# LayerNorm sums moved from TensorE to GpSimd, a fourth row buffer for the convolution and a slack rule in TensorE's order, in a four-layer diffusion backbone on eight cores

## The edit

- Unit S runs twice per convolution tile in place of eight times. ScalarE squares y in fp32, and GpSimd adds y ("ya") and its squares ("qa") over four chunks each, 12 additions per tile, in fp32 pieces that lie in the tile's part of H, which is dead from unit A's last read until the LayerNorm's output; the fourth writes bf16 for TensorE. The two PSUM banks are taken at the third index (chunk 3) and not at chunk 0. VectorE's copies to bf16 ("By") fall away, with their buffers.
- The freed space becomes a fourth row buffer G4.
- Three of the 41 RMSNorms (the first context tile, the first latent tile, the last tile of the last one) go without GpSimd: ScalarE squares to bf16 and TensorE sums eight chunks.
- In the planner TensorE first looks for a unit whose inputs have been there for a while (SLACK, per stream), and only then for any that is ready; the table's durations change a little, the three engines beside TensorE prefer units that free a bank when two or fewer are free, and a few set-up transfers move.

```diff
+def by_ones(l, nrm, ti):
+    return (l, nrm, ti) in ((0, 0, CTX), (0, 0, 0), (DEPTH, 0, 3))
...
-        s["S"].append(("S",) + x)
+        if x[2] % 4 == 3:
+            s["S"].append(("S",) + x)
...
+BQ_AFTER = {2: 1, 3: 2, 4: 3, 5: 3, 6: 5, 7: 6}
+NG = 4
...
+SCARCE = 2
+SLACK = {"mod": 6.0, "B": 2.5, "st": 1.0, "proj": 0.5, "sc": 0.3, "pv": 0.4, "rp": 0.3}
...
-                for k, q in heads[e].items():
+                for k, q, slack in [(k, q, True) for k, q in heads[e].items() if e == "PE"] + [(k, q, False) for k, q in heads[e].items()]:
...
+                    if slack and t + SLACK.get(k, 0.5) > now:
                         continue
...
+                    if len(free_banks) <= SCARCE and any(g[0] == "bank" for g in gives.get((e, u), ())):
+                        key -= 3.0
...
-    G4 = [ac("g4_%d" % i, [128, 4, 540], BF16) for i in range(3)]
-    YBF = [ac("ybf%d" % i, [128, 512], BF16) for i in range(2)]
-    YSQ = [ac("ysq%d" % i, [128, 512], BF16) for i in range(2)]
+    G4 = [ac("g4_%d" % i, [128, 4, 540], BF16) for i in range(NG)]
...
-                    e.wait_ge(pool_ad, NTH[("ad", l, nrm, ti, 5)])
-                    for c in (6, 7):
-                        mm = e.matmul(ps[0][:, 0:n], ONES[:, :], H[:, c, t0:t0 + n], start=c == 6, stop=c == 7)
+                    if by_ones(l, nrm, ti):
+                        e.wait_ge(act["sq"], NTH[("sq", l, nrm, ti, 7)])
+                        for c in range(8):
+                            mm = e.matmul(ps[0][:, 0:n], ONES[:, :], H[:, c, t0:t0 + n], start=c == 0, stop=c == 7)
+                    else:
...
-                    e.wait_ge(dve["By"], dwk(u) + 1)
-                    e.matmul(b0[:, 0:n], ONES[:, :], YBF[dwk(u) % 2][:, 0:n], start=c == 0, stop=c == 7)
-                    e.wait_ge(act["Bq"], dwk(u) + 1)
-                    e.matmul(b1[:, 0:n], ONES[:, :], YSQ[dwk(u) % 2][:, 0:n], start=c == 0, stop=c == 7).then_inc(pe["S"], 1)
+                    e.wait_ge(pool_ya, NTH[("ya",) + u[1:]])
+                    e.matmul(b0[:, 0:n], ONES[:, :], H[:, 6, t0:t0 + n], start=c == 3, stop=c == 7)
+                    e.wait_ge(pool_qa, NTH[("qa",) + u[1:]])
+                    e.matmul(b1[:, 0:n], ONES[:, :], H[:, 7, t0:t0 + n], start=c == 3, stop=c == 7).then_inc(pe["S"], 1)
...
-                    e.tensor_copy(YBF[m % 2][:, 0:n], YB[:, c, 0:n]).then_inc(dve["By"], 1)
...
+                elif k in ("ya", "qa"):
...
+                    first = halves(c - 1) if k == "ya" and c % 4 == 1 else piece(total, ti)
+                    second = halves(c) if k == "ya" else piece(2, ti)
+                    out = piece(total, ti) if c % 4 < 3 else H[:, 6 + total, t0:t0 + n].rearrange("p (a b) -> p a b", a=2)
...
+                    e.tensor_tensor(out, first, second, ALU.add).then_inc(done, 1)
```

More of the change, by code:

```diff
@@ L266, in sided @@
     act = {k: [] for k in ("head", "s1", "sq", "st", "nm", "sc", "rc", "V", "fold", "Ag", "Bi", "Bq", "lnm", "lnr", "lnp")}
-    dve = {k: [] for k in ("s1", "s2", "mod", "ab", "nm", "fo", "K", "Q", "rp", "U", "bd", "mk", "dn", "fi", "O", "A", "w4", "By", "lnv", "lnp", "C")}
-    pool = {k: [] for k in ("consts", "taps", "ad", "nm")}
+    dve = {k: [] for k in ("s1", "s2", "mod", "ab", "nm", "fo", "K", "Q", "rp", "U", "bd", "mk", "dn", "fi", "O", "A", "w4", "lnv", "lnp", "C")}
+    pool = {k: [] for k in ("consts", "taps", "ad", "ya", "qa", "nm")}
     sp = {k: [] for k in ("x", "pwf", "rope", "zero", "A", "ld", "fo")}
@@ L277, in sided @@
         act["sq"] += [("sq",) + n + (c,) for c in range(8)]
-        pool["ad"] += [("ad",) + n + (k,) for k in range(6)]
+        if not by_ones(*n):
+            pool["ad"] += [("ad",) + n + (k,) for k in range(6)]
         for c in range(8):
@@ L298, in sided @@
         act["lnp"].append(("lnp",) + x)
-        dve["By"].append(("By",) + x)
+        if x[2] % 4:
+            pool["ya"].append(("ya",) + x)
+            pool["qa"].append(("qa",) + x)
         dve["lnp"].append(("lnp",) + x)
@@ L388, in needs @@
         elif k == "st":
-            out.append(("POOL", ("ad",) + u[1:] + (5,)))
+            out.append(("ACT", ("sq",) + u[1:] + (7,)) if by_ones(*u[1:]) else ("POOL", ("ad",) + u[1:] + (5,)))
         elif k == "K":
@@ L417, in needs @@
         elif k == "S":
-            out += [("DVE", ("By",) + u[1:]), ("ACT", ("Bq",) + u[1:])]
+            out += [("POOL", ("ya",) + u[1:]), ("POOL", ("qa",) + u[1:])]
         elif k == "C":
@@ L430, in needs @@
             out.append(resid(*u[1:]))
-            if u[4] in SQ_AFTER:
+            if u[4] in SQ_AFTER and not by_ones(*u[1:4]):
                 out.append(("POOL", ("ad",) + u[1:4] + (SQ_AFTER[u[4]],)))
@@ L453, in needs @@
         elif k == "Bq":
-            out.append(("ACT", ("Bi",) + u[1:]))
+            out += [("ACT", ("Bi",) + u[1:]), ("PE", ("A", l, u[2], 7))]
+            if u[3] in BQ_AFTER:
+                out.append(("POOL", ("qa", l, u[2], BQ_AFTER[u[3]])))
         elif k == "lnm":
@@ L509, in needs @@
                 out.append(("PE", ("B",) + CONV[dwk(u) - 3]))
-        elif k == "By":
-            out.append(("ACT", ("Bi",) + u[1:]))
         elif k == "lnv":
@@ L515, in needs @@
             out.append(("ACT", ("lnr",) + u[1:3]))
-        if k == "By" and dwk(u) >= 2:
-            out.append(("PE", ("S",) + CONV[dwk(u) - 2]))
     elif eng == "POOL":
@@ L520, in needs @@
             out.append(("ACT", ("sq",) + u[1:4] + (AD_AFTER[u[4]],)))
+        elif k in ("ya", "qa"):
+            out += [("ACT", ("Bi" if k == "ya" else "Bq",) + u[1:]), ("PE", ("A", l, u[2], 7))]
+            if u[3] == 7:
+                out.append(("PE", ("S", l, u[2], 3)))
         elif k == "nm":
@@ L527, in needs @@
         elif k == "taps":
-            out.append(("PE", ("sc", 0, 0, 0)))
+            out.append(("SP", ("zero",)))
     elif eng == "SP":
@@ L544, in needs @@
             out += [("SP", ("A", l, right(l, u[2]), u[3])), ("SP", ("zero",))]
-            if dwk(u) >= 3:
-                out.append(("PE", ("B",) + CONV[dwk(u) - 3]))
+            if dwk(u) >= NG:
+                out.append(("PE", ("B",) + CONV[dwk(u) - NG]))
         elif k == "fo":
             out.append(("DVE", u))
-    if k == "Bq" and dwk(u) >= 2:
-        out.append(("PE", ("S",) + CONV[dwk(u) - 2]))
     return out
@@ L560, in banks_of @@
     k = u[0]
-    if k == "rp" or (k in ("pv", "S") and u[3] > 0):
+    if k == "rp" or (k == "pv" and u[3] > 0) or (k == "S" and u[3] == 7):
         return 0
@@ L597 @@
               "Bq": 0.63, "lnm": 0.6, "lnr": 1.3, "lnp": 0.82},
-      "DVE": {"s1": 0.7, "s2": 0.75, "mod": 0.17, "ab": 0.5, "nm": 0.75, "fo": 0.75, "K": 1.4, "Q": 1.4, "rp": 0.7, "U": 0.7, "bd": 0.7, "mk": 0.74,
-              "dn": 0.7, "fi": 0.7, "O": 0.75, "A": 0.7, "w4": 1.25, "By": 0.45, "lnv": 2.1, "lnp": 1.4, "C": 0.75},
-      "POOL": {"nm": 1.31, "ad": 1.31, "load": 0.85, "consts": 3.0, "taps": 1.7},
[3 rows of a table added]
       "SP": {"x": 0.4, "pwf": 0.4, "rope": 0.8, "zero": 9.0, "A": 0.4, "ld": 1.5, "fo": 0.4}}
-DMA = {"x": 8.4, "pwf": 1.1, "rope": 2.1, "zero": 1.0, "A": 0.6, "ld": 2.3, "fo": 2.1, "load": 7.2, "consts": 3.0, "taps": 0.9}
-LANDS = 1.6
-SMALL = {"s1", "s2", "K", "Q", "V", "O", "st", "nm", "sq", "ad", "Ag", "A", "B", "S", "C", "lnp"}
+DMA = {"x": 8.4, "pwf": 1.1, "rope": 2.1, "zero": 1.0, "A": 0.6, "ld": 2.3, "fo": 2.1, "load": 7.0, "consts": 3.0, "taps": 0.9}
+LANDS = {"SP": 1.6, "POOL": 2.8}
+SMALL = {"s1", "s2", "K", "Q", "V", "O", "st", "nm", "sq", "ad", "Ag", "A", "B", "S", "C", "lnp", "ya", "qa"}
 TABLE_OF = {"st": 1, "sc": 1, "rc": 1, "lnr": 1, "Ag": 2, "lnp": 3}
 SIGNAL = 0.2
+SCARCE = 2
+SLACK = {"mod": 6.0, "B": 2.5, "st": 1.0, "proj": 0.5, "sc": 0.3, "pv": 0.4, "rp": 0.3}
 LATER = {("DVE", "w4"): 1.5, ("DVE", "lnp"): 1.0, ("DVE", "nm"): 0.5, ("ACT", "sq"): 0.5, ("ACT", "lnp"): 0.3}
@@ L621, in duration @@
     us = US[eng][u[0]]
+    if u[0] == "st" and eng == "PE" and by_ones(*u[1:]):
+        us = 1.8
     if u[0] in SMALL and tile_of(u) == CTX:
@@ L686, in __init__ @@
                             n_ev += 1
-                            events.append((max(moved + LANDS, now), n_ev) + q.popleft()[1])
+                            what = q.popleft()[1]
+                            events.append((max(moved + LANDS[what[0]], now), n_ev) + what)
             moved = now
@@ L712, in __init__ @@
                     if t is None:
+                        continue
+                    if slack and t + SLACK.get(k, 0.5) > now:
                         continue
@@ L843, in build @@
     DWT = fix("DWT", [128, 512], BF16)
-    ZED = fix("ZED", [128, 32], BF16)
     ar0 = fix.o
@@ L937, in build @@
         act = {k: sem("act_" + k) for k in ("s1", "sq", "stl", "st", "nm", "sc", "rcl", "rc", "V", "fold", "Ag", "Bi", "Bq", "lnm", "lnl", "lnr", "lnp")}
-        dve = {k: sem("dve_" + k) for k in ("s1", "s2", "mod", "ab", "nm", "K", "Q", "rp", "U", "bd", "mk", "dn", "fi", "O", "A", "w4", "By",
```

(76 more changed lines are left out.)

## The program it belongs to

```python
def rms_norm(z, g):
    zf = zf * lax.rsqrt(jnp.mean(zf * zf, axis=-1, keepdims=True) + NORM_EPS)
    return (zf * g.astype(jnp.float32)).astype(z.dtype)

def conformer_conv(h, w_pw1, w_dw, b_dw, ln_g, ln_b, w_pw2):
    a1, a2 = jnp.split(h @ w_pw1, 2, axis=-1)
    g = a1 * jax.nn.sigmoid(a2)
    y = lax.conv_general_dilated(g, ...) + b_dw      # depthwise, 31 taps, over the sequence
    mu = jnp.mean(yf, axis=-1, keepdims=True)        # over the 1024 channels
    var = jnp.mean(jnp.square(yf - mu), axis=-1, keepdims=True)
    yf = (yf - mu) * lax.rsqrt(var + NORM_EPS) * ln_g + ln_b
    return (yf * jax.nn.sigmoid(yf)) @ w_pw2

def reference(...):
    for l in range(DEPTH):
        hx = modulate(rms_norm(x, norm1_g[l]), sh1, sc1)
        out_x = even_mixer(hx, ...) if l % 2 == 0 else conformer_conv(hx, ...)
        x = x + g1 * out_x
        x = x + g2 * (square(relu(modulate(rms_norm(x, norm2_g[l]), sh2, sc2) @ mlp_w1[l])) @ mlp_w2[l])
    return rms_norm(x, final_g)
```

## Where the time went without the edit

| | before |
|---|---|
| median of three runs | 3185.23 us |
| the profiled execution's own time | 3175.18 us |
| its span in the trace, slowest core | 3173.7 us (3156.9 to 3173.7 over the cores) |
| TensorE busy | 2964.4 us (93%) |
| VectorE busy | 2002.5 us (63%) |
| ScalarE busy | 1199.1 us (38%) |
| GpSimd busy | 454.1 us (14%) |
| mean granted TensorE clock, cores | 0.978 to 0.982 |
| chain that ended last, by engine | PE 72%, DMA 11%, DVE 6%, issue 4%, ACT 3%, POOL 2% |

### One profiled run, no edit

How to read it: one execution, slowest core, us unless ns; L and a number is a source line. 1 busy time by engine, 2 the same in 40 slices (tenths; PEclk the granted TensorE clock), 3 DMA queues, 4 the chain that set the end, 5 groups by cost and what they waited for, 6 DMA issues and landing times.

```text
span 3173.7 us, 53165 instructions; the slowest of 8 cores (3156.9 to 3173.7 us)
## 1 busy us (share of the span) xinstructions
PE 2964.4 (93%) x17914; PEld 1381.2 (44%) x17914; DVE 2002.5 (63%) x2992; ACT 1199.1 (38%) x1906; POOL 454.1 (14%) x412
## 2 busy tenths in 40 slices
PE   2889999999999889999999889999999989999996
PEld 1333455544543444454454333444444434444442
DVE  1746765666664768566668657655666557866667
ACT  3636621111554655111117547211116555511113
POOL 2302200000220303100004003100003011200004
PEclk9989999999999999999999999999999999999998
DMA  9680177311224676841131120575122476133112
GB/s 171 118 118 16 28 107 111 49 27 27 55 55 118 95 140 94 121 76 27 27 54 21 21 47 1 93 117 84 27 40 38 112 137 126 14 54 54 27 27 106
DMA packets 210979, 220.84 MB, mean 70 GB/s; under 512 B 13088, under 2 KB 183584, under 8 KB 210720
## 3 DMA queue, kind: packets, MB, share of 16 engines
q0 software_dynamic: 143136, 147.97, 31.6%
q1 hardware_dynamic: 67584, 69.47, 8.4%
HBM read 347.96 MB, written 17.40 MB: 115 GB/s over the span
## 4 chain that ended last, share of the span: by engine, by line
PE 72%; DMA 11%; DVE 6%; issue 4%; ACT 3%; POOL 2%; SPq 1%; DVEq 0%; ACTq 0%; POOLq 0%
PE ps L1004 26%; PE ps L996 25%; DMA wr<-w_mod 6%; PE ps L1123 4%; PE ps L1114 3%; PE ps L1133 2%; PE ps L1150 2%; DMA g<-gscratch 2%; DMA gscratch<-gst 2%; PE ps L1025 2%; PE ps L1046 2%; DVE TMP L1339 1%; POOL HF L1497 1%; PE ps L1082 1%; PE ps L1009 1%
## 5 line engine op out<-in xcount | busy, mean ns | idle before, releaser
L1004 PE MATMUL ps<-hid,wr 128*128 128x512 bf16 (+1 forms) x4608 | 983.1, 370 | 17.4 <-DVE hid L1298 15.7
L996 PE MATMUL ps<-H,wr 128*128 128x512 bf16 (+1 forms) x4608 | 969.4, 367 | 2.7 <-DVE X L1304 1.3
L1304 DVE SCALAR_TENSOR_TENSOR X<-ps,MODV,X 128x512 f32<-128x512 f32 (+1 forms) x1152 | 799.0, 717 | 108.1 <-PE ps L1004 50.4
L1175 ACT ACTIVATE RB<-ps 128x512 f32<-128x512 f32 (+1 forms) x576 | 329.1, 572 | 1315.9 <-PE ps L996 1294.1
L1298 DVE TENSOR_TENSOR hid<-RB 128x512 bf16<-128x512 f32 (+1 forms) x576 | 400.3, 698 | 534.1 <-ACT RB L1175 528.7
L1004 PEld LDWEIGHTS ps<-hid,wr 128*128 128x128 bf16 x4608 | 448.8, 98 | 515.0 <-issue 42.8
L996 PEld LDWEIGHTS ps<-H,wr 128*128 128x128 bf16 x4608 | 448.6, 98 | 490.6 <-issue 8.5
L1497 POOL TENSOR_TENSOR HF<-HF 128x512 f32<-128x512 f32 (+1 forms) x164 | 213.7, 1303 | 558.5 <-ACT HF L1182 548.5
L1123 PE MATMUL ps<-H,wr 128*128 128x512 bf16 (+1 forms) x1152 | 245.2, 369 | 2.3 <-ACT H L1209 1.9
L1339 DVE SCALAR_TENSOR_TENSOR TMP<-X,AB,RST 128x512 f32<-128x512 f32 (+1 forms) x296 | 227.9, 803 | 26.2 <-ACT RST L1198 19.9
L1182 ACT ACTIVATE HF<-X 128x512 f32<-128x512 f32 (+1 forms) x328 | 188.1, 598 | 143.0 <-DVE X L1312 45.1
(11 more groups left out here) (99 smaller groups left out, 1825.5 us busy)
## 6 DMA issues: line engine op xcount, KB each, us to landing
wr<-w POOLq DMA_DIRECT2D x64, 1024.0 KB, 10.2
wr<-w_mod POOLq DMA_DIRECT2D x48, 1024.0 KB, 9.0
g<-gscratch SPq DMA_DIRECT2D x256, 135.0 KB, 3.3
wh<-pw POOLq DMA_DIRECT2D x22, 512.0 KB, 6.2
X<-xT SPq DMA_DIRECT2D x4, 2048.0 KB, 11.4
wr<-pw POOLq DMA_DIRECT2D x8, 1024.0 KB, 8.7
gscratch<-gst SPq DMA_DIRECT2D x64, 128.0 KB, 1.8
outT<-outb SPq DMA_DIRECT2D x16, 512.0 KB, 2.9
```

The costliest lines, as they stand in the source:

```text
L996: mm = e.matmul(ps[0][:, 0:n], w[:, c, hc * 128:(hc + 1) * 128], H[:, c, t0:t0 + n], start=c == 0, stop=c == 7)
L1004: mm = e.matmul(ps[0][:, 0:n], w[:, c, oc * 128:(oc + 1) * 128], HID[i % 2][:, c, 0:n], start=c == 0, stop=c == 3)
L1175: e.activation(RB[r][:, 0:n], PS[PLAN.bank[u][0]][:, 0:n], AF.Relu).then_inc(act["s1"], 1)
L1304: e.scalar_tensor_tensor(x, PS[PLAN.bank[u][0]][:, 0:n], gate(l, 1, oc, s), x, ALU.mult, ALU.add).then_inc(dve["s2"], 1)
```

## Forecast, written ahead of the run

The prediction took TensorE to bound the kernel. Fewer matmuls 19, row waits 16, RMSNorm waits 15, modulation weights 8 and clock 8, less 11 for GpSimd's additions, made 55 us: 3130 us, 8 times in 10 between 3085 and 3180.

## Measured

Change in run time: -1.1%.

| | before | after |
|---|---|---|
| median of all runs | 3186.0 us | 3152.76 us |
| median of the undisturbed runs | 3185.23 us | 3149.70 us |
| ratio of the undisturbed runs | | 0.9893 (95%: 0.9871 to 0.9915) |
| span of core 7 in the trace | 3173.7 us | 3146.0 us |
| mean granted TensorE clock, core 7 | 0.979 | 0.978 |

The kernel is 1.1% faster: 33 us by the medians of all runs, 35.5 us by those of the undisturbed ones, where 55 us were forecast.

What follows compares the result with a forecast made beforehand.

Steps and rivals of the forecast that it cites:

- TensorE bounds the kernel, and 90 matmuls fewer are worth 19 us: LayerNorm sums: 108 matmuls go, 22 us; three norms summed by TensorE alone add 18, about 3 us; net 19 us.
- The fourth buffer and slack take half of the row waits: Convolution: fourth row buffer and 2.5 us of slack take about half of TensorE's 32.6 us of row waits, 16 us.
- GpSimd's additions cost 11 us: LayerNorm sums: 108 GpSimd additions, 140 us more, chain behind each tile's last chunk and share the weight-load queue; 11 us back.
- Slack takes 8 us of the waits for modulation weights inside the MLPs: MLPs: slack of 6 us takes the part inside them of 46.6 us of waits for modulation weights, some 8 us.
- Slack and the three norms without GpSimd take 15 us of the waits before the RMSNorm sums: RMSNorm sums: slack and three norms without GpSimd take about 15 us of TensorE's 37.8 us of waits for GpSimd's additions.
- 8 us of clock: TensorE: a fuller engine may be granted more clock, some 8 us.
- VectorE's copies of y to bf16 were off the path: LayerNorm sums: VectorE's copies were taken to be off the path, with no gain counted for dropping them.

## Review

### Why the sum came out at some 35 us and not at 55

The main cause of the outcome is the slack rule in TensorE's planned order (TensorE first takes work whose inputs have been there for a while). With it taken out of the changed kernel the time was 3199.9 us, 50 us more and slower than before the change; added alone to the kernel before, it gave 3143.2 us, 38 us less than the kernel before beside it (3181.5 us). Moving LayerNorm's sums to GpSimd took part of that back: with the additions cut to 16 of 512 columns and every engine's order kept, the kernel took 3123.4 us, 26 us less than as changed (3149.7 us).

From run to run the change divides so: the slack rule alone 38 us less; with the rest of the change but neither the moved sums nor the fourth buffer 3124.4 us, another 19 us less; with the sums moved 3138.6 us, 14 us more; with the fourth buffer too 3149.7 us, 11 us more. The last step is between two groups of runs and not clear of noise by the ratios to the kernel before (0.987 and 0.9893). The forecast, as near as its terms can be matched, was 32 us less for the slack (rows 16, modulation weights 8, clock 8), 15 us for the RMSNorm's waits and 8 us for the sums (19 less 11 for the additions). So the moved sums are where it failed: they lost 14 us where 8 were to be won. That the slack came near its size is in part luck: with the rule alone the waits for modulation weights fell by 22 us where 8 were forecast, and other waits rose by 18 us that were not. Term by term:

- *TensorE bounds the kernel, and 90 matmuls fewer are worth 19 us.* The count was right; what it is worth in time was not shown. On core 7 the span fell by 27.7 us at the same sum of TensorE's waits (197.0 us before, 197.3 us after), and its busy time by 28.3 us. But with the slack rule alone and every matmul kept the busy time fell by 24.4 us too (2964.4 to 2940.0), so that the fall does not price the matmuls. The work was also bought with waits: with the sums back on TensorE and three row buffers, the slack rule kept, the waits were 159.5 us, and the 108 matmuls more did not make it slower than the kernel with short additions (3124.4 and 3123.4 us).
- *The fourth buffer and slack take half of the row waits (TensorE waiting for the convolution's shifted rows), 16 us.* This step failed. They went from 32.6 to 34.4 us. Slack alone did halve them, to 16.2 us in the kernel before with the rule added; GpSimd's additions doubled them again: 34.4 us in the changed kernel, 18.6 us with the additions cut short. The fourth buffer has no part in it: with the plan for three buffers, row waits were 35.8 us with three and 36.7 us with four, at 3138.6 us and 3134.6 to 3136.8 us.
- *GpSimd's additions cost 11 us.* The direction was right, the size was not: 26 us. The prediction saw room on an engine that was busy for 14% and looked for the cost in the chain behind a tile's last chunk. Direct waits of TensorE for those sums are only 3.3 us (0.3 and 3.0). The rest arrives through other engines: with short additions VectorE's weights for the convolution take 91.5 in place of 105.9 us and the RMSNorm product 233.8 in place of 248.8 us, and the convolution stages' waits are 50.0 in place of 81.8 us. How much is VectorE's lengthening and how much the later statistics was not separated; an addition that lasts as long and leaves VectorE undisturbed was not tried.
- *Slack takes 8 us of the waits for modulation weights inside the MLPs.* Mis-sized: 14.4 of the 46.6 us lay behind the start, and all of it went; the 30.3 us that are left are four waits at the start.
- *Slack and the three norms without GpSimd take 15 us of the waits before the RMSNorm sums.* Right in size: 37.8 to 23.7 us, 14 us. It was not the slack: with the slack rule alone waits of 33.9 us for GpSimd's additions before these sums are left, and with everything but the rule the waits before these sums are 23.5 us. What is left are mainly the waits for the first tile's squares, 17.0 us with those of the last tile.
- *8 us of clock.* It went the other way: the mean of the eight cores was 0.981 before and 0.977 after, and core 7, on which the waits are read, was granted 0.979 and 0.978. It was there without the moved sums: with the slack rule alone the mean was 0.986, against 0.982 of the kernel before beside it.
- *VectorE's copies of y to bf16 were off the path.* Nothing speaks against it, but the 33 us of copies that fell away came back as longer instructions: on core 7 VectorE is busy for 39 us more than before (2041.6 against 2002.5 us).

The waits of core 7 close like this: 16 us less for modulation weights, 14 us less before the RMSNorm sums, 2 us more for rows, and 29 us more for everything else (80.0 to 108.9 us). The prediction had only its 11 us for these. Among them are VectorE's squared hidden values (15.7 to 22.1 us) and its rotary products (3.6 to 11.7 us). With short additions these two hardly fall (21.1 and 10.3 us), so they come with the planned order and not with the time of the additions; what in the order makes them stays open.

### What to carry to other kernels

Where a static order is planned with assumed durations, let the busiest engine prefer work whose inputs have been there for a while: that alone took 1.1% off here. It took 22 us off the waits for modulation weights and 16 us off those for the convolution's rows, while others grew by 18 us, and the granted clock rose (0.982 to 0.986). Moving small matmuls to an idle engine is not free because that engine is idle: price what its instructions do to the engine that works beside it on other data, stage by stage. A part that adds work to an engine is tested best by shortening its instructions in the same order, since every change of the plan moves other things too: two kernels with the sums put back or moved differed by 14 us with three row buffers in both, and by 25 us with a fourth in one.

### What the runs showed of the hardware

In these rows an fp32 addition on GpSimd and a VectorE instruction with two SBUF inputs do not run side by side. In a stretch of the changed kernel (core 7, layer 3's convolution; start, us, engine, count) and in the same place with short additions:

```profile
2583.18 1.48 POOL L1541 TENSOR_TENSOR HF<-HF,yb 128x512 f32<-128x512 f32 x1 [0.92 <-ACT yb L1276]
2584.34 0.75 DVE L1342 SCALAR_TENSOR_TENSOR X<-ps,MODV,X 128x512 f32<-128x512 f32 x1 [0.81 <-PE ps L1174]
2584.62 1.27 POOL L1541 TENSOR_TENSOR HF<-HF 128x512 f32<-128x512 f32 x1
...
2597.58 1.35 POOL L1541 TENSOR_TENSOR HF<-yb 128x512 f32<-128x512 f32 x1 [4.40 <-ACT yb L1276]
2597.70 3.46 DVE L1369 SCALAR_TENSOR_TENSOR TMP<-X,AB,RST 128x512 f32<-128x512 f32 x2
2598.89 1.72 POOL L1541 TENSOR_TENSOR HF<-HF 128x512 f32<-128x512 f32 x1
...
2604.74 2.66 POOL L1541 TENSOR_TENSOR HF<-HF,yb 128x512 f32<-128x512 f32 x1 [4.13 <-ACT yb L1276]
2605.05 1.21 DVE L1466 TENSOR_TENSOR w<-ID,DWT 128x1024 bf16<-128x1024 bf16 x1
```

```profile
2558.89 0.27 POOL L1541 TENSOR_TENSOR HF<-yb 128x16 f32<-128x16 f32 x1 [6.35 <-ACT yb L1276]
2559.01 1.41 DVE L1369 SCALAR_TENSOR_TENSOR TMP<-X,AB,RST 128x512 f32<-128x512 f32 x2
```

The two RMSNorm products take 3.46 us beside two full additions and 1.41 us beside a short one: 2.05 us more, most of the time that the additions overlap them. The weights' product kept its 1.21 us at 2605.05, and there the addition lasted 2.66 us, about its own 1.27 us and that product's time. The instruction at 2584.34, which has one input in PSUM, took its 0.75 us beside two additions that followed on each other, and they took 1.48 and 1.27 us. The Trainium skill, "SBUF — State Buffer", section "SBUF: two separate sides", says that GpSimd and VectorE share a pair of ports that is locked for a whole instruction, also by a VectorE instruction with two SBUF inputs while GpSimd reads SBUF, and that the other one stands still; these rows agree, and the loser can be either.
